# Two reorderings in a two-block fp32 layer kernel: projection pieces against scores in the attention rounds, and the first slabs of the feed-forward

## What was changed

In the attention rounds the first piece of a step is issued ahead of the scores. At the start of the feed-forward three low parts of slabs (11 of pair 1, S3 and 22 of pair 0) are made by VectorE instead of GpSimd, each at a place in VectorE's order, and the load of pair 2 and the products wait on VectorE for them. ScalarE issues the norm's root and the first product's copy ahead of the high parts S3 and 22 of pair 1. No product or amount of data changes.

```diff
@@ attention, TensorE
             for s in range(-TILES - SHIFT, STEPS):
                 q, n = stream(s)
-                if 0 <= s + 2 < STEPS:
-                    scores(s + 2)
                 if q == 0 and n == 0:
                     rstd_spread("rstd12", S2, bs[:, 0, :])
                 if q == 0 and n == 3:
                     rstd_spread("rstd1", G[1], bs[:, 1, :])
                 if q < ROUNDS:
                     piece(q, PIECE_AT[n][0])
+                if 0 <= s + 2 < STEPS:
+                    scores(s + 2)
@@ feed-forward
+        LOWS_BY_DVE = ((1, "11"), (0, "S3"), (0, "22"))
@@ SyncE
-                    S.wait(sp, "pool", "low 22", p - 2)
+                    S.wait(sp, "dve" if p == 2 else "pool", "low 22", p - 2)
@@ GpSimd
             made_sum(0, "S3", raw_part(0, "11"), raw_part(0, "21"), ALU.subtract)
-            low(1, "11")
-            low(0, "S3")
-            low(0, "22")
             S.wait(g_, "dve", "sums' low part 2 3")
@@ TensorE
-                S.wait(pe, "pool", f"low {name}", p)
+                S.wait(pe, "dve" if (p, name) in LOWS_BY_DVE else "pool", f"low {name}", p)
@@ ScalarE
-            slabs_high(1, UP_ORDER[1:])
+            slabs_high(1, UP_ORDER[1:5])
             S.wait(act, "pe", "out2 summed")
             S.mark("act", "out2 root", act.activation(rN, S2[:, 0:TT], ACT.Sqrt, scale=1.0 / D, bias=epsc))
             first_copied(1)
+            slabs_high(1, UP_ORDER[5:])
             S.wait(act, "pe", "out2 spread")
@@ VectorE
+            def slab_low(p, name):
+                S.wait(v, "act", f"high {name}", p)
+                do(f"low {name}", v.tensor_tensor(slot_lo[name], slab_source(p, name), slot_hi[name].bitcast(F32), ALU.subtract), p)
+
+            slab_low(1, "11")
             for j in range(PAIRS_OF):
                 fourth_sums(j)
@@
             for j in range(PAIRS_OF):
                 third_sums(j)
+            S.wait(v, "pool", "made S3", 0)
+            slab_low(0, "S3")
             me("sums 2", PAIRS_OF - 1)
             for js in parts_of:
                 sums_low(2, js)
+            slab_low(0, "22")
             S.wait(v, "act", "out2 square", KT - 3)
```

## The computation

```python
for l in range(DEPTH):
    h = rmsnorm_2(x, attn_norm_g[l])
    proj = h @ w_in[l]
    fq, fk, fv, f_logit, sq, sk, sv = jnp.split(proj, splits, axis=-1)
    ...
    o_fox = fox_attention(split_heads(fq, N_FOX_HEADS), split_heads(fk, N_FOX_HEADS),
                          split_heads(fv, N_FOX_HEADS), log_f)
    o_sb = stick_breaking_attention(split_heads(sq, N_SB_HEADS), split_heads(sk, N_SB_HEADS),
                                    split_heads(sv, N_SB_HEADS))
    o = jnp.concatenate([rmsnorm_2(merge_heads(o_fox), fox_out_g[l]),
                         rmsnorm_2(merge_heads(o_sb), sb_out_g[l])], axis=-1)
    x = x + o @ w_out[l]
    h = rmsnorm_2(x, ffn_norm_g[l])
    u = causal_dwconv(h @ w_up[l], conv_w[l], conv_b[l])
    gate, val = jnp.split(u, 2, axis=-1)
    x = x + (jax.nn.silu(gate) * val) @ w_down[l]
return rmsnorm_2(x, final_norm_g)
```

## Where the time went without the edit

| what | value |
| --- | --- |
| median of 3 runs | 2547.94 us (2546.5 to 2552.3) |
| profiled execution, its own time | 2548.83 us |
| span of the profile | 2547.0 us |
| PE busy | 2499.9 us (98%) |
| DVE busy | 1519.2 us (60%) |
| ACT busy | 1009.7 us (40%) |
| POOL busy | 1059.3 us (42%) |
| PE busy in 1240 to 1640 us (attention rounds) | 198.05 and 197.22 of two stretches of 200 us |
| PE busy in 1860 to 1910 us (start of the feed-forward) | 40.52 of 50 us, granted clock 0.93 |

### Its profile

The page is one execution under the profiler, slowest core; times in us unless marked ns, Lnnn a source line. Parts: engine busy times, 40 slices in busy tenths (PEclk is TensorE's granted clock), DMA queues, the critical chain, the costliest instruction groups (busy, mean ns, idle before and its releaser), DMA issues.

```text
span 2547.0 us, 31625 instructions
## 1 busy us (share of the span) xinstructions
PE 2499.9 (98%) x12610; PEld 2084.2 (82%) x12610; DVE 1519.2 (60%) x1483; ACT 1009.7 (40%) x1416; POOL 1059.3 (42%) x617
## 2 busy tenths in 40 slices
PE   8999999999999999999999999999989999999999
PEld 4888788888788888888888888888868888887887
DVE  4864556665677653444655647375877676675324
ACT  3421044435343431123555556565344444442214
POOL 3665453333433335543121221204557778752320
PEclk9999999999999999999999999999999999999999
DMA  8222231211212134233111101013312222235311
GB/s 338 91 89 73 82 102 50 72 67 67 71 61 76 50 149 174 96 129 106 42 42 34 42 32 44 26 59 133 108 42 100 75 98 77 75 133 215 128 38 67
DMA packets 66238, 226.07 MB, mean 89 GB/s; under 512 B 7816, under 2 KB 11784, under 8 KB 64816
## 3 DMA queue, kind: packets, MB, share of 16 engines
q1 hardware_dynamic: 49824, 169.00, 18.8%
q10 hardware_dynamic: 16272, 55.09, 6.0%
HBM read 174.22 MB, written 45.65 MB: 86 GB/s over the span
## 4 chain that ended last, share of the span: by engine, by line
PE 83%; DVE 8%; issue 3%; ACT 3%; DMA 1%; POOL 1%; SPq 0%; ACTq 0%; DVEq 0%; POOLq 0%
PE G L238 31%; PE G L2897 14%; PE G L2062 10%; PE G L2956 5%; PE G L2120 5%; PE U L2102 2%; PE S L1099 1%; PE S L2968 1%; PE U L2968 1%; PE U L238 1%; PE S L238 1%; PE U L1099 1%; PE G L2089 1%; PE G L2968 1%; PE G L2090 1%
## 5 line engine op out<-in xcount | busy, mean ns | idle before, releaser
L264 POOL TENSOR_TENSOR w_hi<-w_raw,ones 128x1024 fp32r<-128x1024 f32 x67 | 177.7, 2652 | 529.1 <-PE G L238 472.2
L269 POOL TENSOR_TENSOR w_lo<-w_raw,w_hi 128x1024 fp32r<-128x1024 f32 x88 | 238.7, 2712 | 169.4 <-ACT w_hi L263 164.3
L238 PE MATMUL G<-H_hi,w_hi 128*128 128x512 f32 x928 | 290.2, 394 | 1.0 <-ACT silu_zB L724 0.7
L238 PE MATMUL G<-H_lo,w_hi 128*128 128x512 f32 x928 | 285.9, 389 | 0.0
L238 PE MATMUL G<-H_hi,w_lo 128*128 128x512 f32 x928 | 285.8, 389 | 0.0
L238 PEld LDWEIGHTS G<-H_lo,w_hi 128*128 128x128 f32 x928 | 174.2, 188 | 36.5
L238 PEld LDWEIGHTS G<-H_hi,w_lo 128*128 128x128 f32 x928 | 174.2, 188 | 36.4
L238 PEld LDWEIGHTS G<-H_hi,w_hi 128*128 128x128 f32 x928 | 171.6, 188 | 37.0 <-issue 3.7
L1999 POOL TENSOR_TENSOR w_lo<-w_raw,w_hi 128x1024 fp32r<-128x1024 f32 x24 | 59.4, 2473 | 308.9 <-ACT w_hi L2246 308.9
L2120 PEld LDWEIGHTS G<-att_v,probsT 128*128 128x128 f32 x1152 | 146.3, 191 | 12.8 <-ACT probsT L2275 4.0
L2062 PE MATMUL G<-A_hi,w_hi 128*128 128x512 f32 x368 | 152.0, 413 | 3.7 <-DVE projected L2478 3.4
(11 more groups left out here) (605 smaller groups left out, 6247.3 us busy)
## 6 DMA issues: line engine op xcount, KB each, us to landing
w_raw<-w_in SPq DMA_DIRECT2D x65, 512.0 KB, 3.3
up_raw<-w_up SPq DMA_DIRECT2D x44, 512.0 KB, 4.9
pre_raw<-w_in SPq DMA_DIRECT2D x30, 512.0 KB, 3.3
act_d<-made SPq DMA_DIRECT2D x22, 512.0 KB, 2.9
wm<-w_mod SPq DMA_DIRECT2D x8, 1024.0 KB, 18.4
w_raw<-w_out SPq DMA_DIRECT2D x16, 512.0 KB, 3.4
x_d<-x ACTq DMA_DIRECT2D x16, 512.0 KB, 2.9
x<-x_d SPq DMA_DIRECT2D x16, 512.0 KB, 9.1
```

The source lines that it names most:

```text
L238: mm = nc.tensor.matmul(dst[:, n * NB:n * NB + c], w[:, k, :], m[:, k, n * NB:n * NB + c], start=first, stop=last)
L264: eng.tensor_tensor(dst, src, ones.unsqueeze(1).to_broadcast([P, kt, P]), ALU.mult)
L269: nc.gpsimd.tensor_tensor(w_lo[:, slot, 0:kt, :], w_raw[:, slot, 0:kt, :], w_hi[:, slot, 0:kt, :].bitcast(F32), ALU.subtract).then_inc(w_r ...
```

## Timing with the edit

Change in run time: +0.28%.

The changed kernel takes 2554.68 us (median of 12 runs, 2551.99 to 2566.32) against 2547.86 us (median of 12) before. The ratio is 1.0028 with a 95% interval of 1.0019 to 1.0037: slower by about 7 us, outside the stated range.

A forecast was written before the change was run, and what follows sets the result against it. The prediction took TensorE to bound the kernel, so its idle time counts. From 2547.9 us it took 6 us for the feed-forward (3.9 + 2) and 1 us for the attention rounds: 2541 us, range 2536 to 2547.

The forecast's parts named there:

- The attention rounds: Attention rounds: issuing the piece ahead of the scores gives VectorE its evacuations earlier; 1 us booked as gain.
- The bound of 4.9 us: Attention rounds: the rotation can win at most TensorE's waits there, 3.4 + 1.5 us.
- the sentence on the other side: Attention rounds: evacuation waits lose the scores' cover, about 1.5 us in seven rounds, 2552 us; slower by over 0.2%: chance 0.08.
- Later scores: Attention rounds: later scores hold up the sigmoids; with lost cover, about 1.5 us in each of seven rounds.
- The spread's wait, 3.9 us: Feed-forward start: ScalarE's root ahead of two high parts runs some 5 us sooner, removing the whole 3.9 us wait.
- The low parts, about 2 us: Feed-forward start: fourth sums 3.1 us shorter, low parts take back about 1, leaving about 2 of S3's 3.0 us.
- The feed-forward sum, 6 us: Feed-forward start: 3.9 us from the spread's wait plus 2 us for S3, about 6 us gained.

## Review

### Why the prediction was wrong

The main cause of the slower time is that TensorE lost the work that covered its wait for VectorE's evacuations, the passes that take a finished half of the projections out of its bank. At six places of a round a piece begins a new half in the same bank, and may not start before VectorE has evacuated the half before it. With scores moved behind these pieces alone, and all else as before, the kernel took 2559.69 us, ratio 1.0047 (1.0030 to 1.0063), and the pieces waited 14.6 us in all. With scores moved behind all the other pieces it took 2547.8 us, ratio 0.9994 (0.9985 to 1.0004), with 3.6 us of waits, as the kernel before (3.4 us).

- **The attention rounds: wrong, and in sign.** The prediction said that issuing the piece ahead of the scores keeps the time from piece to piece and gives VectorE its evacuations earlier, and booked a gain of 1 us. The stage became 10.5 us longer (566.3 to 576.8 us). The step that failed is the premise that an evacuation comes when its piece is done. In the step of the changed kernel that was read in the timeline, the half was done at 1389.25 us and its evacuation began at 1392.07, when VectorE had finished the tile ahead of it in its order. VectorE was idle at 1389.25, waiting for ScalarE's sigmoid of that tile until 1389.73. An earlier piece then buys nothing, and a piece that stands ahead of the scores stands in front of work that TensorE could have done. The Trainium skill, "PSUM — Partial Sum Buffer", section "Engine vs sequencer instructions", says that the queues of VectorE, ScalarE and GpSimd are strictly first in, first out and that matmuls keep program order; the trace agrees, with TensorE idle for 1.44 us up to 1392.89 while scores stood behind the waiting piece, though ScalarE had done its last reading of their bank at 1390.67. An evacuation placed ahead of the tile in VectorE's order was not tried.
- **The bound of 4.9 us: one-sided.** The prediction added TensorE's waits of the old order, for the evacuations and for the transposed output (3.4 + 1.5 us), and took their sum as what could be won. It priced the loss only in the sentence on the other side: the cover of the scores lost, about 1.5 us in each of seven rounds, 2552 us. That is the mechanism that happened, and a time slower by over 0.2% was given 0.08. Its size, 7 x 1.5 = 10.5 us, fits the stage by luck: it had seven waits grow, and fifteen waits of 0.32 to 1.44 us came of it, 11.0 us more in all. The 0.47 us seen before was what remained of a longer gap once the scores had run in it. Moving the scores exposed 1.44 us there and opened eight waits that had shown nothing (7 to 15 in number).
- **Later scores: not a cause.** The same sentence also named later scores that hold up the sigmoids. ScalarE did wait longer for them (its two rows of waits for the masked scores in this stage went from 6.3 and 6.3 us to 39.8 and 29.2), but with late scores in ten of sixteen steps they rose to 17.4 and 23.1 us and the time did not move. There it is idle time off the path. In the other six steps, with scores behind these pieces alone, the evacuation that was read began 1.59 us after its half was done, as before the change.
- **The spread's wait, 3.9 us: right.** The prediction had the norm's root, issued ahead of two high parts on ScalarE, take away TensorE's whole wait ahead of the spread of the norm's diagonals. That wait is gone. The root runs 28.2 us after the first up product instead of 35.7, ahead of the two high parts.
- **The low parts, about 2 us: right.** The prediction had VectorE make three low parts in GpSimd's place, so that product S3 waits about 2 us less for the low parts of the third sums. The low parts took 0.68 to 0.69 us each, the fourth sums fell from 5.84 to 2.73 us, as forecast, and the wait from 2.96 to 1.21 us, 1.75 less. The Trainium skill, "SBUF — State Buffer", section "Who interferes with whom", says that a VectorE instruction with two SBUF inputs contends with a GpSimd instruction that reads SBUF; these durations with and without GpSimd at work agree.
- **The feed-forward sum, 6 us: too high.** The stage gained 4.7 us in the full change and 3.5 to 4.8 us over all profiles, a fifth to two fifths less. At the end of the spread the changed kernel was 6.2 us ahead (41.5 us behind the first up product before, 35.4 after), but that match is partly luck, as two effects of the clock that the prediction left out nearly cancel there: the spread took 1.88 us instead of 3.78, and the twelve matmuls ahead of it 4.4 us instead of 3.0, in part at a granted clock of 0.50. Left out, too, were the waits behind the spread. With the earlier spread, VectorE's passes of 1.22 us ran beside GpSimd's sums and took 1.98 and 2.32 us, and TensorE waited 1.10 us for VectorE where it had not waited. Some 7 us later it waited 1.27 us instead of 0.34: VectorE waited there for a copy of ScalarE, which had stood 4.18 us waiting for GpSimd's sums, against 2.72 before. After this wait the changed kernel was 4.7 us ahead (56.4 and 51.7 us behind the first up product).

With the attention half alone the ratio was 1.0054 (1.0037 to 1.0070), with the feed-forward half alone 0.9994 (0.9982 to 1.0006). The two add to +0.48%, above the +0.28% (0.19 to 0.37) of both together but within what their intervals allow; in the one profile of the attention half some 5 us stand in the last round, most of them in longer busy time of TensorE at a low clock.

### What to carry to other kernels

Before moving work ahead of other work on an in-order engine, ask for each wait what runs in the gap now: a short measured wait can be the rest of a long one that other work fills. The instruction that may wait belongs behind the work that is ready, and whether it will wait is read from the other engine's order, not from when its input is done. Where the passes of one engine stretch while another works beside them (5.84 us against 2.73 here), taking small passes over from the other can cost less than it gives back (three passes of 0.7 us here against 3.1 us), but look at what the faster stage runs into next.

### What the hardware showed that was not expected

Before the change TensorE waited 3.93 us for the diagonals, and the spread behind it ran at a granted clock of 0.50, the 1.2 GHz level:

```profile
1891.40:1895.30 3.90, 3.86 (x5) 1.79 (x6) 0.58 (x1) 0.04 (x1) 3.60 (x3) 0.50 0.00 0
```

After it, without the wait, the clock was at 1.00 (2.4 GHz) there:

```profile
1896.60:1898.60 2.00, 2.00 (x7) 0.98 (x6) 0.00 (x0) 1.16 (x3) 1.20 (x2) 1.00 0.00 0
```

So the four matmuls of the spread cost 3.78 us in one and 1.88 in the other, and at this place the removed wait gave back more than its length. Over the stage less of that is left: TensorE's busy time fell by 1.4 us (427.9 to 426.5), because part of the low clock only moved ahead. The product just ahead of the spread begins behind a wait of 1.28 us in both kernels. Before the change its twelve matmuls then ran at 1.00 and took 3.0 us; after it the clock was 0.50 from 1892 to 1895 us and they took 4.4 us.

Two runs with the old feed-forward order, the attention half alone and the scores moved behind the six starting pieces alone, show the same trade. Their clock fell earlier in the stage, the spread then waited only 2.5 us and took 2.7 us, and the stage was as long (438.2 and 438.5 us) as in the run with a wait of 4.0 us and a spread of 3.78 us (438.4 us). The length of a wait alone did not give its price.

In the run with the attention half alone a wait of 1.31 us in the last round stood ahead of 12.8 us at a mean clock of 0.60. With the feed-forward half alone, whose attention is the old one, a wait of 1.42 us at that place stood ahead of a shorter stretch at 0.50 (1750 to 1752 us). The full change had a like wait of 1.24 us there and kept 1.00 over its last 56.2 us of attention. What tells them apart was not tried.
